# Expert blocks of 32 rows on four column groups, with a third set of expert weights and result buffers

## The chip, the core and the metric

The kernel runs on one core of a Trainium2 chip. Five engines work side by side: PE (TensorE, matmuls; PEld is its weight loads), DVE (VectorE), ACT (ScalarE), POOL (GpSimd, which here mainly issues DMAs) and SP (SyncE, which here only issues DMAs). They wait for each other through semaphores. The metric is the device time of one launch in microseconds, the median of several runs.

## The reference

Two layers. Each is a mixer (attention, retention, gates, an output projection) and then a mixture of 32 experts, which is all that the change touches:

```
h = rms_norm(x, norm_g)                          # 512 tokens x 1024
g_idx = argmax(softmax(h @ w_rg))                # one of 4 groups
e_w, e_idx = top_k(softmax((h @ w_re) of that group), 2)   # two of its 8 experts
for each expert e, for its tokens:
    y = (silu(h @ w_gate[e]) * (h @ w_up[e])) @ w_down[e]  # 1024->512, 1024->512, 512->1024
x = x + sum over the two experts of weight * y
```

All is float32. One expert's weights are three matrices of 2 MB (2048 KB), 6.29 MB together, so a layer reads 201 MB of them.

## The kernel before

In a layer the mixer runs as a fixed list of tiles (PLAN, with 21 weight chunks of 2 MB each that SP loads two ahead). After it the second normalisation makes hn, PE turns it to hT, and the router's logits (L718) go to DVE, which finds each token's two experts, the number of blocks of every expert (nblk) and each token's place in them.

Then comes the expert loop (Fori over pairs of experts, L845 to L881 on PE). An expert's tokens are cut into blocks of BLK = 64 rows; every expert has at least one block. For a block:

- gather (L828): PE multiplies a selection matrix of zeros and ones (sel, made by DVE at L1366 and L1370) with hn, which puts the block's 64 rows into PSUM. A result of 64 rows fills only half of the 128 columns of the array, so the 1024 columns of hn are sent as two halves, one through each column group (h = 0, 1), to partitions 0 to 63 and 64 to 127.
- ACT copies the rows (xrow, L1068), PE turns them (L837, four transposes), DVE copies them (L1380). This is done one block ahead.
- gate and up (L860): 8 steps of k with two column groups each. The last one raises u_full.
- ACT does silu (L1077), DVE multiplies (L1406), PE turns the activations (L867, two transposes), DVE copies (L1408).
- down (L877): 4 steps of k, two groups; the last one raises y_full. ACT copies the result (yrow, L1081), POOL writes it to DRAM (results_by_slot, L574) with two DMAs.

PE's order in the loop is: gate and up of this block, gather of the next, turn the activations, turn the next rows, down. The weights lie in two sets: set 0 (p = 0) in ring, set 1 in mix. SP (expert_weights, L456) refills gate and up of a set when u_full of the expert in it has come, and down when its y_full has come. Experts 0 and 1 are loaded during the last chunks of the mixer. There is one yrow, so ACT waits for the write of the block before (y_out).

After the loop POOL gathers each token's two results (L583), DVE adds them to X (L1104), and the next layer's mixer starts.

Of the kernel before, what the change touches and what calls it, by code (L numbers as in the profile page):

```python
# [16 lines left out]
F32 = mybir.dt.float32  # L17
# [4 lines left out]
ALU = mybir.AluOpType  # L22
# [3 lines left out]
P = 128  # L26
# [12 lines left out]
BLK = 64  # L39
# [11 lines left out]
          ("decay", RH * T), ("iota4", NT * NG), ("iota32", NE), ("group32", NE), ("iota64", BLK),  # L51
# [9 lines left out]
def shape_constants():  # L61
# [34 lines left out]
    put("iota64", np.arange(BLK, dtype=np.float32)[None, :].repeat(P, 0))  # L96
# [93 lines left out]
SLOT_MIX = [10, 10, 0]  # L190
SLOT_USES = [s + NE // 2 for s in SLOT_MIX] + [NE // 2] * 3

# [22 lines left out]
def program(nc, x, rel_bias, mix_norm, w_in, q_norm, k_norm, sinks, w_branch_a, w_branch_b, w_out,  # L215
# [5 lines left out]
    with ctx:  # L221
# [16 lines left out]
        hT = sb("hT", [P, KD, T])  # L238
        ring = sb("ring", [P, 3, 4096])
# [4 lines left out]
        rg = sb("rg", [P, 4, T])  # L244
# [6 lines left out]
        sq = sb("sq", [P, 2, T])  # L251
        rr = sb("rr", [P, T])
        rot = sb("rot", [P, 2, T])
# [5 lines left out]
        small = sb("small", [P, 160])  # L259

# [57 lines left out]
        xrow, yrow = hT[:, 0, :], hT[:, 1, :]  # L318
        xTe = hT[:, 2, :].rearrange("q (j h r) -> q j h r", j=4, h=2)
        act_s, act_g = hT[:, 3, 0:256], hT[:, 3, 256:512]  # L320
        act_T = hT[:, 4, 0:256].rearrange("q (j h r) -> q j h r", j=2, h=2)
        sel = PT[:, 0, :, :].rearrange("p a b -> p (a b)").rearrange("p (t s) -> p t s", t=NT)
        seq = [ST[:, 256 * k:256 * (k + 1)].rearrange("p (t s) -> p t s", t=NT) for k in range(2)]
        gate_up = [ring[:, 0:2, :], mix[:, 0:2, :]]

# [16 lines left out]
        over = ST[0:NE, 1104:1112]  # L342
# [9 lines left out]
        w_arr = [sem(f"w_arr{i}") for i in range(6)]  # L352
# [71 lines left out]
        y_out = sem("y_out")  # L424
# [14 lines left out]
        def _(sp):  # L439
# [8 lines left out]
            def expert_weights(l, e, p, which):  # L448

                s = 3 * p + which  # L450
                src = (w_gate, w_up, w_down)[which][bass.ds(l, 1), bass.ds(e, 1)]
                if which == 2:
                    dst, src = slot4[s], src.rearrange("a b (k q) n -> q (a b k) n", q=P)
# [4 lines left out]
            for l in range(DEPTH):  # L458


                sp.dma_start(gains[:, 0, :], mix_norm[bass.ds(l, 1), :].to_broadcast([P, D])).then_inc(gain_in, 16)
# [7 lines left out]
                sp.wait_ge(u_full, sp.snap(before_last) + 1)  # L469
# [25 lines left out]
                for e, w, ch in ((1, 1, NCH - 3), (1, 0, NCH - 3), (0, 1, NCH - 2), (0, 0, NCH - 1), (0, 2, NCH - 1),  # L495
# [8 lines left out]
                    expert_weights(l, e, e, w)  # L504
                sp.wait_ge(routed, l + 1)
                sp.sem_inc(passed_sp, 1)
                with sp.Fori(0, NE // 2 - 1) as i:
                    for p in range(2):

                        n = sp.value_load(nblk[0:1, bass.ds(i * 2 + p, 1)], min_val=1, max_val=8)  # L510
                        sp.reg_add(cnt, cnt, n)
                        c = sp.snap(cnt)
                        sp.wait_ge(u_full, c + 1)
                        expert_weights(l, i * 2 + (p + 2), p, 0)
                        expert_weights(l, i * 2 + (p + 2), p, 1)
                        sp.wait_ge(y_full, c + 1)
                        expert_weights(l, i * 2 + (p + 2), p, 2)
                n = sp.value_load(nblk[0:1, NE - 2:NE - 1], min_val=1, max_val=8)
                sp.reg_add(cnt, cnt, n)
                sp.reg_mov(before_last, cnt)  # L520
                n = sp.value_load(nblk[0:1, NE - 1:NE], min_val=1, max_val=8)
                sp.reg_add(cnt, cnt, n)
# [3 lines left out]
        def _(pl):  # L526
# [12 lines left out]
            for hh in range(2):  # L539
                skew = bass.AP(rel_dram.tensor, CHUNK - 1, [[NREL - 1, CHUNK], [CHUNK * NREL, HEADS], [1, BAND]])  # L540
                pl.dma_start(bias[CHUNK * hh:CHUNK * (hh + 1), :, :], skew).then_inc(bias_in, 16)
# [3 lines left out]
            for i in range(MAXBLK * BLK // P):  # L545

                pl.dma_start(ybuf[i * P:(i + 1) * P, :], zero).then_inc(y_out if i == 0 else zero_out, 16)
# [3 lines left out]
            pl.wait_ge(zero_out, 16 * (MAXBLK * BLK // P - 1))  # L551
            pl.wait_ge(y_out, 16)
            pl.sem_inc(zeroed, 1)
            for l in range(DEPTH):
# [12 lines left out]
                with pl.Fori(0, NE) as e:  # L567
                    nb = pl.value_load(nblk[0:1, bass.ds(e, 1)], min_val=1, max_val=8)
                    with pl.Fori(0, nb):
# [8 lines left out]
                c = pl.snap(cnt)  # L578
                pl.wait_ge(y_out, c * 32 + 16)
# [7 lines left out]
                for t in range(NT):  # L587
                    W(cmb, 2 * NT, 2 * t + 2)
                    pl.sem_inc(passed_pl, 1)
                    pl.dma_start(out[0, t * P:(t + 1) * P, :], X[:, t, :]).then_inc(out_st[t], 16)  # L590
                for t in range(NT):
# [6 lines left out]
        def _(pe):  # L598
# [10 lines left out]
            for l in range(DEPTH):  # L609
# [211 lines left out]
                def gather():  # L821
# [4 lines left out]
                    for t in range(NT):  # L826
                        for h in range(2):
                            ins = pe.matmul(bank[0][BLK * h:BLK * (h + 1), :], sel[:, t, :],  # L828
                                            hn[:, t, 512 * h:512 * (h + 1)], start=(t == 0), stop=(t == NT - 1),
# [3 lines left out]
                def turn_rows():  # L833
                    q = pe.snap(prep)
                    pe.wait_ge(row_done, q + 2)
                    for j in range(4):
# [8 lines left out]
                with pe.Fori(0, NE // 2) as i:  # L845
                    for p in range(2):
                        nb = pe.value_load(nblk[0:1, bass.ds(i * 2 + p, 1)], min_val=1, max_val=8)
                        with pe.Fori(0, nb):
                            c = pe.snap(cnt)
                            q = pe.snap(prep)  # L850
                            for s in (3 * p, 3 * p + 1):
                                base_use = SLOT_MIX[s] if p == 0 else 0
                                pe.wait_ge(w_arr[s], l * (16 * SLOT_USES[s]) + i * 16 + 16 * (base_use + 1))
                            pe.wait_ge(xt_done, q)


                            for k in range(KD):
                                for h in range(2):
                                    o = k * F + h * (F // 2)
                                    ins = pe.matmul(bank[2][BLK * h:BLK * (h + 1), :], xTe[:, k % 4, k // 4, :],  # L860
                                                    gate_up[p][:, :, o:o + F // 2],
                                                    start=(k == 0), stop=(k == KD - 1), skip_group_check=True)
                            ins.then_inc(u_full, 1)
# [579 lines left out]
```

## Time and profile before

| | us |
|---|---|
| median of 3 runs (2275.39 to 2276.6) | 2276.31 |
| the profiled execution, its own time | 2274.03 |
| its span, first to last instruction | 2272.4 |
| PE busy in the span | 2119.6 (93%) |
| first gather of the first layer's loop starts | 618.69 |
| last down of the first layer's loop starts | 1111.13 |
| first gather of the second layer's loop starts | 1741.00 |
| last down of the second layer's loop starts | 2233.64 |

The two expert loops are 44% of the span. The mean granted TensorE clock is 0.977 of full speed.

### The profile page before, as it was taken

How to read it: one execution, taken by the hardware profiler on the slowest of the kernel's cores; microseconds unless marked ns; L12 is line 12 of the kernel's file. 1: busy time of each engine (PE TensorE's matmuls, PEld its weight loads, DVE VectorE, ACT ScalarE, POOL GpSimd, SP SyncE). 2: the span in 40 equal slices, each digit the busy share in tenths (PEclk: the TensorE clock that was granted, in tenths of full speed). 3: DMA queues.
4: the chain of work that ended last, by engine and by line, in shares of the span. 5: the costliest groups of instructions: out<-in, count | busy, mean ns of one | idle time of the engine just before them, and what ended most of it. 6: DMA issues, size and time to landing. Idle time of an engine off the chain costs nothing. (4 is left out here: it accounts for less than half of the span.)

```text
span 2272.4 us, 29748 instructions
## 1 busy us (share of the span) xinstructions
PE 2119.6 (93%) x10294; PEld 1221.9 (54%) x10295; DVE 888.0 (39%) x1822; ACT 697.2 (31%) x1188; POOL 109.6 (5%) x195
## 2 busy tenths in 40 slices
PE   6999999999899999999679999999997999999993
PEld 4777677788633333333267776777885333333331
DVE  4685575435511111111348755834454111111112
ACT  3346644232211111111234476431322111111110
POOL 3000000000000000000200000000000000000002
PEclk9999999999899999999879999999998999999997
DMA  9622122225489999999912222221353999999994
GB/s 283 264 75 75 38 75 75 74 87 197 173 337 425 423 421 425 422 421 425 330 63 75 75 75 73 75 76 69 117 197 131 415 424 423 422 424 422 421 424 185
DMA packets 121661, 547.28 MB, mean 241 GB/s; under 512 B 16288, under 2 KB 18528, under 8 KB 105040
## 3 DMA queue, kind: packets, MB, share of 16 engines
q1 hardware_dynamic: 107168, 497.06, 54.5%
q0 software_dynamic: 14176, 49.09, 5.9%
q8 instruction: 50, 0.82, 0.1%
q14 instruction: 27, 0.22, 0.0%
q10 hardware_dynamic: 240, 0.09, 0.0%
HBM read 511.87 MB, written 36.44 MB: 241 GB/s over the span
## 5 line engine op out<-in xcount | busy, mean ns | idle before, releaser
L783 PE MATMUL bank<-hT_r,ring_r 128*128 128x512 f32 x1632 | 534.7, 401 | 13.4 <-DVE ring_r L1176 7.7
L783 PEld LDWEIGHTS bank<-hT_r,ring_r 128*128 128x128 f32 x1632 | 310.1, 190 | 95.0 <-issue 29.4
L783 PE MATMUL bank<-X_r,ring_r 128*128 128x512 f32 x816 | 321.1, 393 | 0.0
L1176 DVE TENSOR_TENSOR ring_r<-ring,ring_r 128x1024 fp32r<-128x1024 f32 x166 | 201.6, 1222 | 136.7 <-ACT ring_r L935 133.3
L1406 DVE TENSOR_TENSOR hT<-hT,bank 128x256 f32<-128x256 f32 x64 | 27.0, 421 | 569.6 <-ACT hT L1077 569.6
L828 PE MATMUL bank<-hn,PT 128*64 128x512 f32 x1056 | 242.8, 602 | 4.4 <-DVE PT L1370 4.4
L860 PE MATMUL bank<-ring,hT 128*64 128x512 f32 x1024 | 225.3, 592 | 1.9 <-DVE hT L1380 1.9
L860 PE MATMUL bank<-mix,hT 128*64 128x512 f32 x1024 | 225.2, 592 | 0.0
L935 ACT ACTIVATE ring_r<-ring 128x1024 fp32r<-128x1024 f32 x166 | 172.8, 1052 | 56.1 <-PE bank L783 35.4
L783 PEld LDWEIGHTS bank<-X_r,ring_r 128*128 128x128 f32 x816 | 155.3, 190 | 34.1 <-issue 3.6
L828 PEld LDWEIGHTS bank<-hn,PT 128*64 128x64 f32 x1056 | 77.3, 139 | 157.6 <-issue 155.2
L860 PEld LDWEIGHTS bank<-ring,hT 128*64 128x64 f32 x1024 | 74.2, 137 | 146.5 <-issue 146.5
L860 PEld LDWEIGHTS bank<-mix,hT 128*64 128x64 f32 x1024 | 73.6, 137 | 146.1 <-issue 146.1
L783 PE MATMUL bank<-ring_r,hT_r 128*128 128x512 f32 x384 | 133.3, 394 | 0.0
L1081 ACT ACTIVATE hT<-bank 128x512 f32<-128x512 f32 x64 | 38.2, 597 | 283.4 <-PE bank L877 283.4
L574 POOL DMA_DIRECT2D results_by_slot<-hT x128 | 67.6, 528 | 1054.6 <-ACT hT L1081 1019.8
L877 PE MATMUL bank<-ring,hT 128*64 128x512 f32 x512 | 116.9, 598 | 0.0
L877 PE MATMUL bank<-mix,hT 128*64 128x512 f32 x512 | 116.9, 598 | 0.0
L1077 ACT ACTIVATE hT<-bank 128x256 f32<-128x256 f32 x64 | 24.6, 384 | 284.1 <-PE bank L860 284.1
L1068 ACT ACTIVATE hT<-bank 128x512 f32<-128x512 f32 x66 | 39.4, 597 | 215.6 <-PE bank L828 215.6
L1408 DVE COPY hT<-bank 128x256 f32<-128x256 f32 x64 | 27.2, 425 | 189.1 <-PE bank L867 189.1
L783 PE MATMUL bank<-mix_r,ring_r 128*128 128x512 f32 x256 | 100.7, 394 | 0.0
(190 smaller groups left out, 2346.1 us busy)
## 6 DMA issues: line engine op xcount, KB each, us to landing
mix<-in_w_up SPq DMA_DIRECT2D x32, 2048.0 KB, 18.1
mix<-in_w_gate SPq DMA_DIRECT2D x32, 2048.0 KB, 13.7
ring<-in_w_up SPq DMA_DIRECT2D x32, 2048.0 KB, 17.9
ring<-in_w_gate SPq DMA_DIRECT2D x32, 2048.0 KB, 12.8
ring<-in_w_down SPq DMA_DIRECT2D x32, 2048.0 KB, 15.2
mix<-in_w_down SPq DMA_DIRECT2D x32, 2048.0 KB, 16.0
ring<-in_w_in SPq DMA_DIRECT2D x28, 2048.0 KB, 7.9
results_by_slot<-hT POOLq DMA_DIRECT2D x128, 128.0 KB, 6.3
```

The source lines that it names most:

```text
L574: pl.dma_start(ybuf[bass.ds(g * BLK, BLK), 512 * h:512 * (h + 1)], yrow[BLK * h:BLK * (h + 1), :]).then_inc(y_out, 16)
L783: ins = pe.matmul(ps[:, :], stationary, moving, start=first and j == 0, stop=last and j == 2)
L828: ins = pe.matmul(bank[0][BLK * h:BLK * (h + 1), :], sel[:, t, :], hn[:, t, 512 * h:512 * (h + 1)], start=(t == 0), stop=(t == NT - 1), sk ...
L860: ins = pe.matmul(bank[2][BLK * h:BLK * (h + 1), :], xTe[:, k % 4, k // 4, :], gate_up[p][:, :, o:o + F // 2], start=(k == 0), stop=(k == ...
L877: ins = pe.matmul(bank[4][BLK * h:BLK * (h + 1), :], act_T[:, k % 2, k // 2, :], slot4[s][:, k, h * 512:(h + 1) * 512], start=(k == 0), st ...
L935: ac.activation(hi, w, ACT.Copy).then_inc(hi_done, 1)
L1068: ac.activation(xrow, bank[0][:, :], ACT.Copy).then_inc(row_done, 1)
L1077: ac.activation(act_s, bank[2][:, 0:256], ACT.Silu).then_inc(sg_done, 1)
L1081: ac.activation(yrow, bank[4][:, :], ACT.Copy).then_inc(y_done, 1)
L1176: dv.tensor_tensor(w_r, w, hi.bitcast(F32), ALU.subtract).then_inc(lo_done, 1)
L1406: dv.tensor_tensor(act_g, act_s, bank[2][:, 256:512], ALU.mult).then_inc(ac_done, 1)
L1408: dv.tensor_copy(hT[:, 4, 0:256], bank[3][:, 0:256]).then_inc(aT_done, 1)
```

## The change

A block has 32 rows. A matmul with 32 stationary columns uses one of four column groups, so each step of k is four matmuls of 256 moving columns (h in range(NQ), NQ = 4) in place of two of 512. The number of blocks of an expert is its token count over 32, rounded up, at least one.

There is a third set of weights (SETS = 3): its gate lies where hT was, its up in two halves where rg and sq, rr, rot were, its down where kT, v0, v1 and bias were. Experts go round three sets. The small buffers that were in hT move to work, S and PT. There are three yrow, one per set, each with its own y_out semaphore. A block's result is written with four DMAs of 32 rows of 1 KB. Bias is loaded again for the second layer, the padding of kT is zeroed again, and the next layer's gains are loaded after expert 30 rather than ahead of that wait.

```
-BLK = 64
+BLK = 32
+NQ = P // BLK
+NB_MAX = T // BLK
...
+SETS = 3
+ROUNDS, REST = NE // SETS, NE % SETS
...
                 for e, w, ch in (
-                                 (1, 1, NCH - 3), (1, 0, NCH - 3), (0, 1, NCH - 2), ...
+                                 (2, 2, NCH - 3), (1, 1, NCH - 3), (1, 0, NCH - 3), (0, 1, NCH - 2), ...
...
+                sp.wait_ge(hn_done, (l + 1) * 2 * NT)
+                expert_weights(l, 2, 2, 1)
+                sp.wait_ge(rt_full, l * 3 + 1)
+                expert_weights(l, 2, 2, 0)
                 sp.wait_ge(routed, l + 1)
...
+                def follow(done, e, p):
+                    n = sp.value_load(nblk[0:1, done], min_val=1, max_val=NB_MAX)
+                    sp.reg_add(cnt, cnt, n)
+                    c = sp.snap(cnt)
+                    sp.wait_ge(u_full, c + 1)
+                    expert_weights(l, e, p, 0)
+                    expert_weights(l, e, p, 1)
+                    sp.wait_ge(y_full, c + 1)
+                    expert_weights(l, e, p, 2)
+                with sp.Fori(0, ROUNDS - 1) as i:
+                    for p in range(SETS):
+                        follow(bass.ds(i * SETS + p, 1), i * SETS + (p + SETS), p)
...
                             for k in range(KD):
-                                for h in range(2):
-                                    o = k * F + h * (F // 2)
-                                    ins = pe.matmul(bank[2][BLK * h:BLK * (h + 1), :], xTe[:, k % 4, k // 4, :],
-                                                    gate_up[p][:, :, o:o + F // 2],
+                            for h in range(NQ):
+                                ins = pe.matmul(bank[2][BLK * h:BLK * (h + 1), 0:256], xTe[:, k % 2, k // 2, :],
+                                                gate_up_columns(p, k, h),
                                                 start=(k == 0), stop=(k == KD - 1), skip_group_check=True)
...
-                            for j in range(2):
-                                ins = pe.transpose(bank[3][:, j * P:(j + 1) * P], act_g[:, j * P:(j + 1) * P],
-                                                   C("ident"))
+                        pe.transpose(bank[3][:, 0:P], act_g, C("ident")).then_inc(at_full, 1)
...
-                        for h in range(2):
-                            pl.dma_start(ybuf[bass.ds(g * BLK, BLK), 512 * h:512 * (h + 1)],
-                                         yrow[BLK * h:BLK * (h + 1), :]).then_inc(y_out, 16)
+                        for h in range(NQ):
+                            pl.dma_start(ybuf[bass.ds(g * BLK, BLK), 256 * h:256 * (h + 1)],
+                                         yrow[p][BLK * h:BLK * (h + 1), :]).then_inc(y_out[p], 16)
...
+                if l + 1 < DEPTH:
+                    load_bias()
...
-                        ac.wait_ge(y_out, c * 32 + 16)
-                        ac.activation(yrow, bank[4][:, :], ACT.Copy).then_inc(y_done, 1)
+                        ac.wait_ge(y_out[p], w * (16 * NQ) + 16)
+                        ac.activation(yrow[p], bank[4][:, 0:256], ACT.Copy).then_inc(y_done, 1)
```

On PE, the body of the loop for an expert of set 0, before (names: ring holds the weights, hT the turned rows and activations, PT the selection):

```order
L860 MATMUL bank<-ring,hT 64x512 x16
L823 ISA
L828 MATMUL bank<-hn,PT 64x512 x8
L865 REGISTER_ALU
L867 MATMUL bank<-cst,hT 128x128 x2
L834 ISA
L837 MATMUL bank<-cst,hT 128x128 x4
L839 ISA
L877 MATMUL bank<-ring,hT 64x512 x8
```

The same body now (S holds the turned rows, PT the selection and activations, work the gathered rows):

```order
L924 MATMUL bank<-ring,S 32x256 x32
L884 ISA
L889 MATMUL bank<-hn,PT 32x256 x16
L929 REGISTER_ALU
L930 MATMUL bank<-cst,PT 128x128
L895 ISA
L898 MATMUL bank<-cst,work 128x128 x2
L900 REGISTER_ALU
L936 MATMUL bank<-ring,PT 32x256 x16
```

The order of the steps is the same; each has twice as many matmuls of half the columns, and half as many transposes.

On SP, from the last chunk of the mixer (in_w_out) to the first wait of the loop, before:

```order
L493 DMA ring<-in_w_out 128x8x512 x2
L456 DMA mix<-in_w_up 128x4096
L456 DMA mix<-in_w_gate 128x4096
L456 DMA ring<-in_w_up 128x4096
L456 DMA ring<-in_w_gate 128x4096
L456 DMA ring<-in_w_down 128x4x1024
L456 DMA mix<-in_w_down 128x4x1024
```

The same stretch now (wide and down_62 are the third set):

```order
L522 DMA ring<-in_w_out 128x8x512 x2
L485 DMA down_62<-in_w_down 128x4x1024
L485 DMA mix<-in_w_up 128x4096
L485 DMA mix<-in_w_gate 128x4096
L485 DMA ring<-in_w_up 128x4096
L485 DMA ring<-in_w_gate 128x4096
L485 DMA ring<-in_w_down 128x4x1024
L485 DMA mix<-in_w_down 128x4x1024
L476 DMA wide<-in_w_up 128x2048
L477 DMA wide<-in_w_up 128x2048
L485 DMA wide<-in_w_gate 128x4096
```

Down of the third set stands ahead of the six loads, its up and gate stand behind them and ahead of the loop.

## Rows read from the trace of the kernel before

**Rows 1.** The page's 40 slices of the span: busy tenths of PE and DMA.

```profile
PE   6999999999899999999679999999997999999993
DMA  9622122225489999999912222221353999999994
```

**Rows 2.** Stretches: length, busy us of PE, PEld, DVE, ACT, POOL, granted clock, DMA share, GB/s.

```profile
618.00:634.00 16.00, 13.60 (x54) 4.99 (x56) 3.38 (x14) 1.88 (x2) 0.00 (x0) 0.84 0.01 2
700.00:800.00 100.00, 98.03 (x462) 33.63 (x460) 17.96 (x47) 19.05 (x26) 7.38 (x14) 1.00 1.01 423
```

**Rows 3.** Timeline of one expert on PE: start, duration, engine, line, what, idle before.

```profile
1053.66 7.04 PE L860 MATMUL bank<-ring,hT 128*64 128x512 f32 x32
...
1060.53 3.60 PE L828 MATMUL bank<-hn,PT 128*64 128x512 f32 x16
...
1064.07 0.44 PE L867 MATMUL bank<-cst,hT 128*128 128x128 f32 x2
...
1064.83 0.66 PE L837 MATMUL bank<-cst,hT 128*128 128x128 f32 x4 [0.33 <-ACT hT L1068]
...
1065.42 3.65 PE L877 MATMUL bank<-ring,hT 128*64 128x512 f32 x16
...
1068.90 7.04 PE L860 MATMUL bank<-mix,hT 128*64 128x512 f32 x32
```

**Rows 4.** DMA issues from 640 to 700 us: count, KB each, median us to landing.

```profile
ring<-in_w_gate SPq DMA_DIRECT2D x2, 2048.0 KB, 10.0
```

**Rows 5.** The same and the write queue's share from 1000 to 1060 us.

```profile
q0 software_dynamic: 359, 0.99, 4.1%
...
ring<-in_w_gate SPq DMA_DIRECT2D x2, 2048.0 KB, 16.4
...
results_by_slot<-hT POOLq DMA_DIRECT2D x8, 128.0 KB, 6.8
```

**Rows 6.** Timeline of the first layer's way into the loop, all engines.

```profile
599.03 0.33 SPq L456 DMA_DIRECT2D ring<-in_w_gate  x1
...
601.39 2.08 DVE L1134 SCALAR_TENSOR_TENSOR hn<-X,small,rg 128x1024 f32<-128x1024 f32 x1
...
608.21 0.31 DVE L1327 COPY ST<-bank 128x144 f32<-128x144 f32 x1 [3.24 <-PE bank L718]
...
618.69 5.91 PE L828 MATMUL bank<-hn,PT 128*64 128x512 f32 x16 [2.18 <-DVE PT L1370]
...
626.97 7.09 PE L860 MATMUL bank<-ring,hT 128*64 128x512 f32 x32 [1.01 <-DVE hT L1380]
...
634.26 0.37 SPq L456 DMA_DIRECT2D ring<-in_w_gate  x1
```

**Rows 7.** A stretch in which PE has nothing to do, columns as in rows 2.

```profile
611.00:614.00 3.00, 0.00 (x0) 0.00 (x0) 2.69 (x10) 0.00 (x0) 0.00 (x0) 0.50 1.03 412
```

**Rows 8.** Timeline of the loops' ends, the second gather and its refill.

```profile
1111.13 3.65 PE L877 MATMUL bank<-mix,hT 128*64 128x512 f32 x16
...
1741.00 4.53 PE L828 MATMUL bank<-hn,PT 128*64 128x512 f32 x10 [2.21 <-DVE PT L1370]
...
1756.79 0.36 SPq L456 DMA_DIRECT2D ring<-in_w_gate  x1
...
2233.64 3.65 PE L877 MATMUL bank<-mix,hT 128*64 128x512 f32 x16
```

**Rows 9.** Weight loads of gate and up, 700 to 1000 us: busy us, mean ns.

```profile
L860 PEld LDWEIGHTS bank<-ring,hT 128*64 128x64 f32 x320 | 23.0, 137 | 45.7 <-issue 45.7
```

**Rows 10.** The page's groups: DVE's product, once per block.

```profile
L1406 DVE TENSOR_TENSOR hT<-hT,bank 128x256 f32<-128x256 f32 x64 | 27.0, 421 | 569.6 <-ACT hT L1077 569.6
```

**Rows 11.** Loads of 256 B rows, then of 2 KB rows, columns as rows 2.

```profile
1104.00:1106.00 2.00, 2.00 (x12) 0.72 (x10) 0.00 (x0) 0.00 (x0) 0.00 (x0) 1.00 1.16 244
1114.00:1116.00 2.00, 0.78 (x4) 0.00 (x0) 0.00 (x0) 1.08 (x2) 0.00 (x0) 1.00 1.02 391
```

**Rows 12.** The first refill after DMA stood still, 620 to 660 us.

```profile
ring<-in_w_gate SPq DMA_DIRECT2D x1, 2048.0 KB, 7.6
```

More of the change, by code:

```diff
@@ L188 @@
 assert BRA - 5 >= FIRST_R + UNITS + 2
-SLOT_MIX = [10, 10, 0]
-SLOT_USES = [s + NE // 2 for s in SLOT_MIX] + [NE // 2] * 3
+SETS = 3
+ROUNDS, REST = NE // SETS, NE % SETS
+SLOT_MIX = [10, 10, 0] + [0] * 6
+SLOT_USES = [m + ROUNDS + (s // 3 < REST) for s, m in enumerate(SLOT_MIX)]
 def chunk_use(ch):
@@ L259, in program @@
         small = sb("small", [P, 160])
+        work = sb("work", [P, 1024])
         AA = sb("AA", [P, NT, NE], BF16)
@@ L341, in program @@
         starts = ST[0:NE, 1072:1104]
-        over = ST[0:NE, 1104:1112]
+        over = ST[0:NE, 1104:1104 + NB_MAX]
         const_in = sem("const_in")
@@ L351, in program @@
         gain2_in = sem("gain2_in")
-        w_arr = [sem(f"w_arr{i}") for i in range(6)]
+        w_arr = [sem(f"w_arr{i}") for i in range(9)]
+        up3_arr = sem("up3_arr")
         kv_arr = sem("kv_arr")
@@ L423, in program @@
         y_done = sem("y_done")
-        y_out = sem("y_out")
+        y_out = [sem(f"y_out{p}") for p in range(SETS)]
         y_in = [sem(f"y_in{t}") for t in range(NT)]
@@ L566, in _, with write_results @@
                 pl.reg_mov(glob, 0)
-                with pl.Fori(0, NE) as e:
-                    nb = pl.value_load(nblk[0:1, bass.ds(e, 1)], min_val=1, max_val=8)
+                def write_results(done, p):
+                    nb = pl.value_load(nblk[0:1, done], min_val=1, max_val=NB_MAX)
                     with pl.Fori(0, nb):
@@ new lines, in expert, with arrived @@
+                def expert(done, i, p):
+                    nb = pe.value_load(nblk[0:1, done], min_val=1, max_val=NB_MAX)
+                    with pe.Fori(0, nb):
+                        c = pe.snap(cnt)
+                        q = pe.snap(prep)
+                        def arrived(s):
+                            pe.wait_ge(w_arr[s], i * 16 + (16 * l * SLOT_USES[s] + 16 * (SLOT_MIX[s] + 1)))
+                        arrived(3 * p)
+                        arrived(3 * p + 1)
+                        if p == 2:
+                            pe.wait_ge(up3_arr, i * 16 + (16 * l * SLOT_USES[7] + 16))
+                        pe.wait_ge(xt_done, q)
+                        for k in range(KD):
+                            for h in range(NQ):
+                                ins = pe.matmul(bank[2][BLK * h:BLK * (h + 1), 0:256], xTe[:, k % 2, k // 2, :],
+                                                gate_up_columns(p, k, h),
+                                                start=(k == 0), stop=(k == KD - 1), skip_group_check=True)
+                        ins.then_inc(u_full, 1)
+                        gather()
+                        pe.wait_ge(ac_done, c + 1)
+                        pe.transpose(bank[3][:, 0:P], act_g, C("ident")).then_inc(at_full, 1)
+                        turn_rows()
+                        arrived(3 * p + 2)
+                        pe.wait_ge(aT_done, c + 1)
+                        for k in range(KF):
+                            for h in range(NQ):
+                                ins = pe.matmul(bank[4][BLK * h:BLK * (h + 1), 0:256], act_T[:, k, :],
+                                                slot4[(2, 5, 6)[p]][:, k, h * 256:(h + 1) * 256],
+                                                start=(k == 0), stop=(k == KF - 1), skip_group_check=True)
+                        ins.then_inc(y_full, 1)
+                        pe.reg_add(cnt, cnt, 1)
@@ L884, in _ @@
+                with pe.Fori(0, ROUNDS) as i:
+                    for p in range(SETS):
+                        expert(bass.ds(i * SETS + p, 1), i, p)
+                for e in range(ROUNDS * SETS, NE):
+                    expert(slice(e, e + 1), e // SETS, e % SETS)
         @block.scalar
@@ L895, in _ @@
             ac.reg_mov(prep, 0)
+            written = [ac.alloc_register(f"ac_written{p}") for p in range(SETS)]
+            for p in range(SETS):
+                ac.reg_mov(written[p], 0)
             for l in range(DEPTH):
```

173 lines of the change are left out of this document (90 added, 83 removed).

## The prediction

> **What bounds the kernel now.** I read the 40 slices first, then a table of stretches, then one expert in the timeline, then the landing times. The slices [rows 1] show two long plateaus with PE at 9 and DMA at 9 together; these are the expert loops, one per layer, and everything between the plateaus is left alone by the change but for its ends. Inside a plateau PE is busy 98.03 of 100 us, and the 16 DMA engines have a share of 1.01 at 423 GB/s [rows 2]: both look full, so the question is which one has the last word. The timeline of one expert [rows 3] says PE: gate and up start at 1053.66 and the next expert's at 1068.90, 15.24 us later, made of 6.87 (gate and up), 3.54 (gather), 0.76 (turning the activations and the wait for ACT's copy), 0.59 (turning the rows) and 3.48 (down), with no wait for weights. But DMA is only a step behind: a gate load took 10.0 us from issue to landing early in the loop [rows 4] and 16.4 late [rows 5]. Between the middles of the two stretches (670 and 1030 us) lie 360/15.24 = 23.6 experts, so the backlog grows by 0.27 us per expert and DMA's own period is 15.51 us. Result writes take 4.1% of the engines [rows 5], 0.62 us per expert, so one expert's weights (6.29 MB) cost 14.9 us; 6.29 MB at 423 GB/s gives the same. PE is the bound by 2% too little to matter if only PE were made faster: past 0.3 us per expert DMA becomes the bound. The gain must come from when the DMA stream starts, how many experts it still has to bring, and what is left after the last byte.
>
> **PE's blocks.** The routing, worked out from the reference with its own inputs, gives 32 blocks of 64 in each layer (the trace has 64 in all [rows 10]) and 47 and 49 blocks of 32. Expert 0 has one block in the first layer and two in the second; expert 31 has two in both, expert 30 one. A block of 32 sends half the columns through each of four column groups. If four groups run at once as two do now, the three matmul parts halve: 3.44 + 1.77 + 1.74. Turning activations loses one of two transposes, but the wait for ACT's copy stays, about 0.45; turning rows 0.30. Sum 7.7 us per block. PE then has 47 x 7.7 = 362 and 49 x 7.7 = 377 us per layer, DMA at least 29 x 14.9 = 432: DMA ends last, with PE idle in holes.
>
> A group's rate is the unknown. Four groups give 0.43 us per k step from matmul time (6.87/16). Eight weight loads also fall in a step; the 64-column ones now cost 23.0/320 = 0.072 us each [rows 9], which bounds the step from above at 0.58 if they don't overlap and don't shrink with half the columns. That is a block of 7.7 + 16 x 0.15 = 10.1 us. I take 0.43, because the pairs now overlap fully (6.87 us for 8 pairs) and weight loads hide behind them.
>
> **Start of the loop.** Before, weights of experts 0 and 1 are in flight at 599 and done near 616; DMA then stands still (share 0.01 from 618 to 634 [rows 2]) until SP may refill at 634.26 [rows 6]. The third set fills this: its down weights ride in the earlier gap, up follows the last normalisation (601.39), gate the router's logits (608.21) [rows 6], and at 423 GB/s these 4.2 MB land near 626. They queue behind experts 0 and 1 and so hold nothing up. The first gather (5.91 us at the half clock [rows 6]) halves to about 3.4, ACT's copy, two transposes and DVE's copy take 1.6 instead of 2.4, so gate and up start 5.0 us after the gather starts instead of 8.3; they then last 3.5 to 7.0 us, since the granted clock is 0.50 in 611 to 614 [rows 7] and averages 0.84 over 618 to 634 [rows 2], some 5 us of which are at half. I put the refill 9.8 us after the gather's start (8.5 to 11), where it is 15.57 now. In the first layer that is 628.5. In the second, expert 0's second block (7.7) comes first: 1741.00 + 17.5 = 1758.5, against 1756.79 now [rows 8].
>
> **The stream.** From the refill: 2.6 us of start and landing (a first load of 2 MB landed in 7.6 us [rows 12], 5.0 of it transfer), 29 experts x 14.9 = 432.1, and result writes. A block's writes now move 131 KB in rows of 1 KB instead of 262 KB in rows of 2 KB. Rows of 2 KB pass at 391 GB/s, rows of 256 B at 244 [rows 11]; so 0.31 (today's price per byte) to 0.54 us a block. I take 0.35, near the 2 KB row: 45 x 0.35 = 15.8 and 47 x 0.35 = 16.4. Last weights: 628.5 + 450.5 = 1079.0 and 1758.5 + 451.1 = 2209.6.
>
> **Behind the last byte.** Expert 31's gate and up are in 5 us before its down. PE has waited, so its clock is likely half at first: gate and up 5.4 us, gather 1.8, turning 0.75, down 1.75, then the second block 7.7: 12.4 us after the last byte (10.5 if the clock stays up, 16 if it stays down longer). The loops end at 1091.4 and 2222.0, where the last down matmuls end at 1114.8 and 2237.3 now (start plus 3.65) [rows 8]. Writing the last block costs POOL two more issues (1.1 us), less 0.2 for a shorter copy. Gains: 22.5 and 14.4, together 36.9 us.
>
> **What costs nothing, and under which cover.** The loads of the next layer's gains and first chunk wait for expert 30 as the chunk did; they queue behind expert 31's weights and land some 8 us after the last byte, under PE's 12.4; if the tail is short they cost up to 2 us. Reloading the bias adds two POOL issues and 1 MB long before the first attention step. Zeroing kT is one short DVE step while DVE waits for gathered results. POOL's issues take 7.38/14 = 0.53 us each [rows 2], four per block 2.1 of 7.7 us. ACT now waits for a set's earlier result write only where an expert has two blocks: about 9 us against 7.7, so the copy is 1.4 us late, which the next gate and up (3.4) hide. If PE were the bound, that cover would go.
>
> **The clock.** In this trace the granted clock is 0.50, the lower of its two levels (1.2 of 2.4 GHz), where PE stands still before the loop [rows 7], and it comes back during the first gather [rows 2]. PE will now stand still behind one-block experts, and each such hole can cost some 2 us of half-speed work at the next expert; even 20 per layer are 40 us, against 105 us that PE has to spare (467 from first gate to loop end, less 362). So the sum takes 2 us once, in the tail. The Trainium skill, "TensorE: Matmul & The Clock Gate", section "HAM oscillation — how this bites in real kernels", describes just such a loop, whose waits for DMA make every step start cold, and counts it as a heavy loss; by that rule alone a dense loop that turns into one with holes is a bad trade. The trace agrees that standing still drops the clock; that the loss reaches the end of the program here, no row shows.
>
> **Rivals.** (1) Slower: only two groups run at a time. A block of 32 then costs what one of 64 does, 15.24, and there are half as many again: 47 and 49 of them end 225 and 255 us later than now, about 2755 us. For it: the trace has no four groups anywhere. Against: pairs overlap without loss. It decides from the point where a block costs over 10.2 us (1114.8 - 623.7 over 47; 10.0 in the second layer). (2) Weight loads bind: 10.1 us a block, PE-bound, loops end near 1098 and 2241: about 2265 us, still faster. (3) The loop of three experts and twice the matmuls no longer stays in PE's instruction store, and each jump back waits for a fetch. Priced like a result write's landing (6.8 us under full queues [rows 5]), 10 jumps per layer hide in PE's spare 105 us; with the 15 to 17 inner jumps it is 170 to 184 us per layer, 150 too many in all: about 2390 us. Against: today's loop jumps back after every second expert, and PE is still busy 98 of 100 us [rows 2]. The Trainium skill, "Runtime: NRT & Kernel Launch", section "Instruction fetch mechanics", gives PE room for 2048 instructions and says that a taken branch out of the window stalls for a fetch; some 800 instructions in the new loop would fit, so by it (3) doesn't happen. No run here shows that.
>
> **How the numbers follow.** Against the profiled execution: 2274.0 - 36.9 = 2237.1; against the median, 2276.3 - 36.9 = 2239.4, and I say 2239. Chances: forecast 0.77, (1) 0.07, (2) 0.07, (3) 0.04, something else 0.05. Bounds of the forecast: result writes -4 to +17, refill -2 to +2, tail -4 to +7, and 1% of DMA rate 4 us per layer; mostly not together, so 2218 to 2262, with (2) just outside. A measurement of this kernel can tell about 0.2%, 4.6 us, from no change. Faster 0.82, same 0.04, slower 0.14.
>
> **What would show it.** Right: in the loop DMA share stays near 1.0 at 420 to 425 GB/s from the first refill to the last load; PE waits for DMA before gate and up in most experts and is busy about 80%; a two-block expert repeats every 7.7 us; the refill comes near 628 in the first layer. Wrong: PE dense again (a block over 9.9 us), a DMA share with holes in the loop, result writes with a share over 7%, or a clock of 0.50 over whole experts.

## The result, and the profile after

The changed kernel takes 2238.95 us (median of 4 runs, 2236.66 to 2242.33) where the kernel before took 2275.85 beside it: a ratio of 0.9839, interval 0.9822 to 0.9856, or 36.9 us less. The profiled execution took 2238.03 us, with a span of 2236.4 against 2272.4.

The page's slices, which answer to [rows 1]: busy tenths of PE and DMA. On the plateaus PE falls from 9 to between 6 and 9, and DMA stays at 9.

```profile
PE   6999999999897987896489999999997998977773
DMA  9422122224699999999822221121455999999994
```

Three stretches inside the first loop; columns as in [rows 2].

```profile
700.00:800.00 100.00, 91.06 (x1493) 53.51 (x1485) 20.06 (x80) 18.31 (x39) 21.84 (x44) 0.97 1.01 421
800.00:900.00 100.00, 78.21 (x1167) 44.91 (x1163) 16.02 (x63) 11.60 (x28) 17.87 (x36) 0.88 1.02 423
900.00:1000.00 100.00, 89.44 (x1477) 54.33 (x1473) 19.50 (x77) 16.92 (x38) 23.47 (x48) 0.98 1.02 422
```

PE's 98 busy us of 100 have become 78 to 91, and the bytes flow as before, 421 to 423 GB/s. Between 800 and 900 us the granted clock averages 0.88, so part of the work there ran at the lower level, and the stream lost nothing by it (423 GB/s).

One expert with two blocks on PE (timeline), which answers to [rows 3].

```profile
633.80 3.66 PE L924 MATMUL bank<-mix,S 128*32 128x256 f32 x64
637.25 1.94 PE L889 MATMUL bank<-hn,PT 128*32 128x256 f32 x32
639.12 0.33 PE L930 MATMUL bank<-cst,PT 128*128 128x128 f32 x1
639.68 0.44 PE L898 MATMUL bank<-cst,work 128*128 128x128 f32 x2 [0.24 <-ACT work L1136]
640.05 1.93 PE L936 MATMUL bank<-mix,PT 128*32 128x256 f32 x32
641.80 3.64 PE L924 MATMUL bank<-mix,S 128*32 128x256 f32 x64
```

From start to start: gate and up 3.45, gather 1.87, the two turnings with the wait for ACT's copy 0.93, down 1.75; a block repeats every 8.0 us. The DMA issues from 700 to 1000 us (columns as in [rows 5]) show that gate loads now take 27 to 33 us from issue to landing, where they took 10 to 16:

```profile
q0 software_dynamic: 3968, 4.07, 3.9%
...
ring<-in_w_gate SPq DMA_DIRECT2D x7, 2048.0 KB, 27.4
...
wide<-in_w_gate SPq DMA_DIRECT2D x6, 2048.0 KB, 32.9
...
results_by_slot<-work POOLq DMA_DIRECT2D x128, 32.0 KB, 5.0
```

128 writes are 32 blocks, and 3.9% of 300 us is 0.37 us of all 16 DMA engines per block. The waits from 640 to 1070 us say what PE stands still for (us in total, times, longest). In 13 of the 29 experts that start there, gate and up wait for weights.

```profile
PE bank L924 <- DMA ring<-in_w_up: 30.9, 6, 7.2
...
PE bank L924 <- DMA mix<-in_w_up: 15.1, 3, 5.3
PE bank L898 <- ACT work L1136: 10.3, 43, 0.2
PE bank L924 <- DMA wide<-in_w_up: 10.3, 4, 4.7
```

The ends, from the timelines: the first gather and gate/up of layer 0, the first refill, the last expert's first gate/up and last down of layer 0, the gather and the refill of layer 1, the last down. They answer to [rows 6] and [rows 8].

```profile
618.30 3.64 PE L889 MATMUL bank<-hn,PT 128*32 128x256 f32 x32 [1.92 <-DVE PT L1448]
624.11 5.27 PE L924 MATMUL bank<-ring,S 128*32 128x256 f32 x64 [0.97 <-DVE S L1458]
629.62 0.36 SPq L485 DMA_DIRECT2D ring<-in_w_gate  x1
...
1074.40 5.35 PE L924 MATMUL bank<-mix,S 128*32 128x256 f32 x64 [4.58 <-DMA mix<-in_w_up]
1090.32 1.93 PE L936 MATMUL bank<-mix,PT 128*32 128x256 f32 x32
1719.03 3.64 PE L889 MATMUL bank<-hn,PT 128*32 128x256 f32 x32 [1.81 <-DVE PT L1448]
1736.58 0.35 SPq L485 DMA_DIRECT2D ring<-in_w_gate  x1
2199.25 1.93 PE L936 MATMUL bank<-mix,PT 128*32 128x256 f32 x32
```

The loop of layer 0 ends at 1092.25 (1114.78 before), that of layer 1 at 2201.18 (2237.29). From its gather on, layer 1 takes 482.15 us where it took 496.29.

### The profile page after: what moved, and what is told of

It reads as the page before. It is cut to its first block and busy times, and to the rows that moved or that the text cites. A ratio compares the mean times of both kernels' runs of the same rounds, so it can differ in the third digit from the quotient of the medians.

```text
span 2236.4 us, 47745 instructions
## 1 busy us (share of the span) xinstructions
PE 1959.5 (88%) x18418; PEld 1361.7 (61%) x18419; DVE 883.3 (39%) x2047; ACT 651.2 (29%) x1249; POOL 230.7 (10%) x445
## 5 line engine op out<-in xcount | busy, mean ns | idle before, releaser
L625 POOL DMA_DIRECT2D results_by_slot<-work x384 | 190.7, 497 | 898.0 <-ACT work L1151 843.7
L889 PE MATMUL bank<-hn,PT 128*32 128x256 f32 x3136 | 192.0, 384 | 3.7 <-DVE PT L1448 3.7
L924 PE MATMUL bank<-mix,S 128*32 128x256 f32 x2176 | 140.0, 415 | 44.7 <-DMA mix<-in_w_up 44.7
L924 PE MATMUL bank<-ring,S 128*32 128x256 f32 x1984 | 129.4, 419 | 44.3 <-DMA ring<-in_w_up 39.8
L924 PE MATMUL bank<-wide,S 128*32 128x256 f32 x1984 | 127.1, 413 | 32.9 <-DMA wide<-in_w_up 32.9
L889 PEld LDWEIGHTS bank<-hn,PT 128*32 128x32 f32 x3136 | 113.9, 111 | 61.5 <-issue 4.7
L924 PEld LDWEIGHTS bank<-mix,S 128*32 128x32 f32 x2176 | 83.5, 119 | 97.4 <-issue 66.1
L924 PEld LDWEIGHTS bank<-ring,S 128*32 128x32 f32 x1984 | 76.6, 120 | 95.1 <-issue 68.5
L924 PEld LDWEIGHTS bank<-wide,S 128*32 128x32 f32 x1984 | 75.1, 119 | 82.5 <-issue 54.8
L1151 ACT ACTIVATE work<-bank 128x256 f32<-128x256 f32 x96 | 36.9, 384 | 255.4 <-PE bank L936 216.3
L1243 DVE RECIPROCAL rr<-rr 128x512 f32<-128x512 f32 x20 | 67.1, 3353 | 53.4 <-ACT rr L986 53.4
```

Of the source, the lines that this page charges most:

```text
L625: pl.dma_start(ybuf[bass.ds(g * BLK, BLK), 256 * h:256 * (h + 1)], yrow[p][BLK * h:BLK * (h + 1), :]).then_inc(y_out[p], 16)
L889: ins = pe.matmul(bank[0][BLK * h:BLK * (h + 1), 0:256], sel[:, t, :], hn[:, t, 256 * h:256 * (h + 1)], start=(t == 0), stop=(t == NT - 1) ...
L924: ins = pe.matmul(bank[2][BLK * h:BLK * (h + 1), 0:256], xTe[:, k % 2, k // 2, :], gate_up_columns(p, k, h), start=(k == 0), stop=(k == KD ...
L1151: ac.activation(yrow[p], bank[4][:, 0:256], ACT.Copy).then_inc(y_done, 1)
L1243: link(dv.reciprocal(rr[:, :], rr[:, :]))
```

## The experiments

**Is the weight stream what ends last, and was it not before?** In the next two, the refills inside the loops bring only the first three of the four parts of w_down, so the last part is stale; nothing else is left out.

```diff
-                    expert_weights(l, e, p, 2)
+                    expert_weights(l, e, p, 2, 3)      # of KF = 4 parts
...
```

> The changed kernel, but every refill inside the expert loops brings only three of the four parts of w_down (1.5 MB in place of 2 MB; the fourth part stays as an earlier expert left it, so that part of the results is not the right expert's). Theory (the DMA stream ends last): at 14.9 us per 6.29 MB, 0.52 MB are 1.24 us, and 29 refills of a layer 36 us. PE needs 47 x 8.0 = 376 us, the stream still 396 and the writes, so almost all of it shows: 2239 - 72 = 2167, up to 2185 where the two-block experts that open the second layer make DMA wait for PE. Rival (PE or the chain around it ends last in the changed kernel too): no change, 2239.

Measured 2169.92 us (2167.98 to 2170.09), ratio 0.9536 (0.952 to 0.9552): 69 us less than the changed kernel, of 72 that the bytes are worth. PE still waits for DMA (37 us from 640 to 1040 us), and a gate load still takes 23.5 to 28.4 us to land. The stream ends last.

> The kernel before, with the same smaller refills (three of four parts of w_down, so that part of the results is not the right expert's). Theory (PE ends last by 0.3 us per expert): no change, 2274 to 2277, and a gate load's landing time no longer grows through the loop. Rival (DMA was the bound before as well, and the gain came from the third set alone): 30 refills a layer x 1.24 us, 2276 - 74 = 2202.

Measured 2274.56 us, ratio 0.9998 (0.9989 to 1.0008): the same bytes taken away, and nothing moves. Its stretches and a gate load's landing from 1000 to 1060 us:

```profile
700.00:800.00 100.00, 97.69 (x460) 33.59 (x458) 18.55 (x48) 19.44 (x27) 7.24 (x14) 1.00 1.00 397
...
ring<-in_w_gate SPq DMA_DIRECT2D x2, 2048.0 KB, 8.0
```

The landing stays at 8.0 us (7.9 from 640 to 700 us), where it had grown to 16.4 [rows 5]: the backlog that the prediction inferred from the growth is gone. The DMA share, however, still reads 1.00, though the engines bring less in the same time, 397 GB/s in place of 423. A share of 1.0 was thus no sign of which engine binds; the landing times show whether the stream keeps up.

In the kernel before it did not quite keep up. By the prediction's own numbers DMA needs 15.51 us per expert and PE 15.24, so the stream is the slower of the two; PE ends last only because the lead of two sets of weights just lasts to the end of the loop. The last up load of layer 0, issued at 1076.57, lands 22.1 us later, 0.7 us before the last expert's gate and up need it (kernel before, DMA issues and timeline):

```profile
mix<-in_w_up SPq DMA_DIRECT2D x1, 2048.0 KB, 22.1
...
1099.38 7.04 PE L860 MATMUL bank<-mix,hT 128*64 128x512 f32 x32
```

In layer 1 the load issued at 2199.09 takes 22.4 us, and gate and up start at 2221.89: 0.4 us to spare.

**What is each half of the change worth?** First two sets of weights in place of three, with blocks of 32 rows (the loads of the third set ahead of the loop go too):

```diff
-SETS = 3
+SETS = 2
...
```

> Blocks of 32 and all else of the changed kernel, but two sets of weights as before. Theory: the refill comes as early as in the changed kernel, but 30 experts instead of 29 have to be streamed after it: 14.9 us more per layer, 2239 + 30 = 2269 (2264 to 2274). DMA does not wait for PE in between, since an expert's last gate and up come 3.5 or 11.5 us after its weights and the next expert still keeps DMA busy for 15. Rival A (a third set brings nothing, the smaller blocks everything): 2239. Rival B (with two sets two-block experts starve DMA): above 2280.

Measured 2262.2 us (2260.13 to 2264.3), ratio 0.9942 (0.9925 to 0.9958). The third set is worth 23 us here, not 30. The refill comes at 628.81, 11.4 us after the gather's start, where the changed kernel has 11.3. The loop ends 13.0 us later in layer 0 and, from its gather on, 15.4 later in layer 1, about one expert's weights each (14.9). In layer 0 the tail takes part of it back: here the last expert's gate and up ran at the full clock (in layer 1 at 5.35 us again). The spans of the two profiled executions differ by 26.0; the rest, 2.4 us, lies between and behind the loops, and why those stretches are shorter stays open.

```profile
1089.10 3.66 PE L918 MATMUL bank<-mix,S 128*32 128x256 f32 x64 [3.56 <-DMA mix<-in_w_up]
```

Then three sets with blocks of 64 rows on two column groups and one result buffer, as before the change (the small buffers, copies and result writes change with the size):

```diff
-BLK = 32
+BLK = 64
...
```

> Three sets of weights as in the changed kernel, but blocks of 64 rows on two column groups with one result buffer, as in the kernel before: the sets alone, without the smaller blocks. Theory: with blocks of 64 rows TensorE needs 15.24 us per expert (the kernel before repeats at that) and the stream 14.9 + 0.35, about as much, so that TensorE decides in the loops and a third set has nothing to hide: 2276 less at most the few us that an earlier first refill gives, 2270 to 2279. Rival: the third set brings the gain by itself, since loads run further ahead: 2246, which is 2276 less the 23 us of the run with two sets plus the 7 us that its prediction named more.

Measured 2272.84 us (2270.27 to 2275.17), ratio 0.9993 (0.9984 to 1.0002). PE is busy 97.7 of 100 us, an expert repeats every 15.24 us (704.38 to 719.62), and no weight load is waited for.

```profile
700.00:800.00 100.00, 97.71 (x460) 33.66 (x462) 18.56 (x48) 12.89 (x22) 7.41 (x14) 1.00 1.01 423
```

So the smaller blocks alone give some 13 us, the third set alone nothing that can be told from 0.2%, and both together 37: a set more pays only once PE is no longer the bound.

**Do four column groups run at once, and from where does PE decide?** Gate and up sent for groups 0 and 1 over all k, then for 2 and 3:

```diff
-                        for k in range(KD):
-                            for h in range(NQ):
+                        for pair in range(2):
+                          for k in range(KD):
+                            for h in (2 * pair, 2 * pair + 1):
```

> The changed kernel with another order of the same gate and up matmuls: column groups 0 and 1 for all eight steps of k, then groups 2 and 3, so at most two groups are at work at a time. Theory (four groups at once is what makes a block 8.0 us): gate and up take 6.9 instead of 3.45 us, a block 11.45, PE passes DMA: 47 x 11.45 = 538 us from 624 puts the first loop's end at 1164 instead of 1092, 49 x 11.45 the second's 85 us later: 2239 + 157 = 2396 (2380 to 2405). Rival (the order does not matter, two groups at a time were enough): 2239.

Measured 2320.65 us (2319.24 to 2322.85), ratio 1.0199 (1.0182 to 1.0216). The direction holds, the size doesn't: a block takes 10.73 us (645.32 to 656.05), not 11.45. The timeline shows why.

```profile
645.32 5.60 PE L925 MATMUL bank<-mix,S 128*32 128x256 f32 x58
650.55 0.41 PE L889 MATMUL bank<-hn,PT 128*32 128x256 f32 x2
650.75 0.39 PE L925 MATMUL bank<-mix,S 128*32 128x256 f32 x2
650.79 0.39 PE L889 MATMUL bank<-hn,PT 128*32 128x256 f32 x2
...
656.05 4.33 PE L925 MATMUL bank<-wide,S 128*32 128x256 f32 x45
```

The gather's first matmuls start at 650.55, about 1 us before the last ones of gate and up (651.19 plus 0.39): the two phases run side by side for that time. That the gather's first groups are free while gate and up still use the last two is the likely reason; the rows do not name the groups. With 47 and 49 blocks of 10.7 us PE needs 503 and 524 us, 35 and 48 more than the changed kernel's loops take from the first gate to the last down; 2239 + 83 is 2322. No wait for DMA is left on PE in the two loops.

The gather sent in pairs instead, a smaller step in the same direction:

```diff
-                    for t in range(NT):
-                        for h in range(NQ):
+                    for pair in range(2):
+                      for t in range(NT):
+                        for h in (2 * pair, 2 * pair + 1):
```

> The changed kernel, with the gather's matmuls sent in pairs of column groups (groups 0 and 1 for all eight row tiles, then 2 and 3), as the gate/up matmuls were in the run that came to 2320.65. There a phase of 3.45 us grew by 2.7 us and not by 3.45; by the same ratio (0.78) the gather of 1.9 us grows by about 1.4 us, and a block takes 8.0 + 1.4 = 9.4 us. Theory: in the loops the weight stream ends last, at 14.9 us per expert and 0.37 us of writes per block, 15.4 us for the mean of 1.5 blocks, while TensorE would need 1.5 x 9.4 = 14.1 us; so the longer block is hidden but for the first refills (+2 us a layer, two blocks each with 1.4 us more) and the last expert (+2 us a layer): 2239 + 2 to 10 us, 2241 to 2249, and TensorE waits for weights less long. Rival: the time follows TensorE's block, and every one of the 96 blocks shows its 1.4 us: 2239 + 96 x 1.4 = 2373.

Measured 2246.77 us (2245.55 to 2248.91), ratio 0.988 (0.9865 to 0.9895). The gather grew by 0.88 us (2.82 where it was 1.94), a block to 8.88 us, not 9.4 (635.41 to 644.29): 96 x 0.88 = 84 us more work on PE, of which 8 show. Layer 0 ends 2.95 us later (1095.20). Layer 1 takes 8.4 us more from its gather on, and most of it is lost at the head, where experts 0 to 2 have two blocks each and hold their buffers for 17.8 us: the refill comes 2.5 us later after the gather, and then the stream is short of orders and moves 361 GB/s where the changed kernel moves 406, some 5 us of 50.

```profile
1750.00:1800.00 50.00, 48.38 (x722) 28.17 (x718) 10.59 (x42) 8.44 (x19) 10.30 (x21) 1.00 0.93 361
```

**Is one result buffer enough?** All blocks write from one buffer:

```diff
-        xrow, yrow = work[:, 0:256], [work[:, 256 * (p + 1):256 * (p + 2)] for p in range(SETS)]
...
+                    p = 0        # for yrow[p] and y_out[p], on ACT and POOL
```

> The changed kernel with one result buffer in place of three: ScalarE may copy the results of a block out of PSUM only when the write of the block before has landed. The trace of the changed kernel shows a block every 8.0 us and a write that lands some 5 to 9 us after its issue, with four issues of 0.5 us each ahead of that. Theory: a write that takes less than the 8 us is out in time, and one that is late is only waited for by ScalarE's copy, which TensorE's next gather, gate/up and activations do not need; with the weight stream ending last, nothing shows: 2239 (2236 to 2243). Rival: ScalarE's queue is in order, so a late copy of results holds the copy of the next block's rows, and the block grows to write time plus copies, some 11 us; then by the run of 2320.65 with its 10.73 us per block the time is about 2330.

Measured 2243.3 us (2240.31 to 2245.99), ratio 0.987 (0.9855 to 0.9885), just past the upper edge of what was expected (2243) and overlapping the changed kernel's runs. The waits from 640 to 1070 us:

```profile
ACT work L1150 <- DMA results_by_slot<-work: 187.0, 32, 8.2
...
PE bank L929 <- DVE PT L1483: 14.7, 13, 2.1
```

ACT's idle time is put down to the write of the block before 32 times (26.4 us in 6 with three buffers). The rival's mechanism does occur, in small: 13 times PE waits for the late activations, up to 2.1 us and 14.7 in all, where the changed kernel does so once, for 1.8. An expert with two blocks still repeats every 8.0 us at the loop's start (633.25, 641.25), and the stream covers the rest; the 4.4 us between the medians are not told apart by these ranges.

**What does the clock cost at the ends?** Matmuls that nobody reads, where PE stands still before it matters: six after the router's logits, two before the first gather, four before the last expert.

```diff
+                def keep_warm(count):
+                    for _ in range(count):
+                        pe.matmul(bank[7][:, :], C("ident"), hn[:, 0, 0:512], start=True, stop=True)
```

> The changed kernel with matmuls that nobody reads put where TensorE waits idle: six after the router's logits and two before the first gather (both layers), four before the last expert's gate/up wait. In the changed kernel the stretch 616 to 626 us ran at a granted clock of 0.50: the first gather took 3.64 us in place of 1.9, the first gate/up 5.27 in place of 3.45; the last expert's gate/up took 5.35 in both layers. Theory: TensorE decides at these three places alone, and the clock there is set by the idle time ahead of them. Layer 0: refill 1.7 + 1.8 = 3.5 us earlier, and the tail 1.9 shorter; layer 1 (its first gate/up took 3.66 already, its gather starts at 0.69 clock): 0 to 1 and 1.9. Sum 7.3 to 8.3: about 2231 (2228 to 2235). Rival: the stretch is decided by something other than TensorE (the lists of tokens at its head, the last bytes at its end), and the clock gives nothing: 2239.

Measured 2227.03 us (2225.92 to 2228.01), ratio 0.9795 (0.9782 to 0.9808), the fastest version: 11.9 us under the changed kernel, and 1 below the range expected. Timeline and a stretch:

```profile
616.09 1.93 PE L894 MATMUL bank<-hn,PT 128*32 128x256 f32 x32
...
620.19 3.66 PE L929 MATMUL bank<-ring,S 128*32 128x256 f32 x64 [1.22 <-DVE S L1465]
...
624.09 0.36 SPq L485 DMA_DIRECT2D ring<-in_w_gate  x1
...
1069.23 3.66 PE L929 MATMUL bank<-mix,S 128*32 128x256 f32 x64 [0.98 <-issue]
```

```profile
616.00:626.00 10.00, 8.05 (x132) 4.92 (x131) 2.57 (x15) 2.31 (x4) 0.00 (x0) 1.00 0.94 357
```

The stretch has a granted clock of 1.00 where the changed kernel's has 0.50 (616 to 624). The first gather takes 1.93 in place of 3.64 us, the first gate/up 3.66 in place of 5.27, and the last expert's the same. Between fixed points of the two profiled runs: from the turning of the last normalised rows (L799) at 603.01 (here 601.56) to the refill 4.1 us less, from there to the last down 1.3, in layer 1 gather to refill 1.8 and refill to last down 1.5: 8.6 us, near the 7.3 to 8.3 expected. The other 3.5 us of the two spans' difference (12.1) lie, but for 0.3, in stretches without such a matmul, and why they are shorter stays open.

The same without the four matmuls before the last expert:

```diff
-                    if e == NE - 1:
-                        keep_warm(4)
```

> The run of 2227.03 without the four matmuls ahead of the last expert: idle matmuls are left at the head of the loops alone. Its trace had the last expert's first gate/up at 3.66 us in place of 5.35 in both layers, and from first refill to last down 461.3 and 463.1 us where the changed kernel has 462.6 and 464.6. Theory: the tail gives 1.3 + 1.5 = 2.8 us and the head the rest: 2227.0 + 2.8 = 2230 (2228 to 2232). Rival: the last expert's gate/up is hidden (the last bytes of w_down land 4.6 us after its start), and the head gives all: 2227.

Measured 2230.8 us (2229.77 to 2233.42), ratio 0.9807 (0.9794 to 0.9821): the tail's matmuls are worth 3.8 us, the head's the rest. Against the run with them, the stretches from refill to last down grow from 461.3 to 462.8 and from 463.1 to 465.6, together 4.0 us (2.8 was expected). The last expert's gate and up are slow again:

```profile
1070.45 5.35 PE L929 MATMUL bank<-mix,S 128*32 128x256 f32 x64 [4.01 <-DMA mix<-in_w_up]
```

The rival, that the last bytes cover the tail, does not fit: no run of the one is as fast as the slowest of the other. The six idle matmuls after the router's logits took 7.1 us in this profiled execution where they took 5.4 in the other: the granted clock was 0.57 from 607 to 611 us, though PE was busy all that time. So idle matmuls do not hold the clock in every execution.

The kernel before with the head's matmuls:

```diff
+                keep_warm(6)     # after the router's logits
+                keep_warm(2)     # ahead of the first gather
...
```

> The kernel before with the same idle matmuls at the head of the loops (six after the router's logits, two ahead of the first gather). There TensorE decides through both loops, so what the first gather gains is gained for good: 5.91 to 3.6 us in layer 0 and 6.25 to 3.6 in layer 1, and 0.3 us each in the small matmuls ahead of it; its first gate/up took 7.09 us already, as every later one. Theory: 2274.35 - 2.6 - 3.0 = 2269 (2267 to 2271). Rival: the change in the run of 2227.03 came from the refill alone, which the kernel before has hidden behind TensorE's work, so nothing shows here: 2274.

Measured 2271.01 us (2269.28 to 2271.96), ratio 0.9983 (0.9974 to 0.9992): 3.6 us less than the kernel before in the same runs, not 5.6. Timeline of the two heads:

```profile
618.21 3.61 PE L806 MATMUL bank<-hn,cst 128*128 128x512 f32 x4
621.75 3.65 PE L834 MATMUL bank<-hn,PT 128*64 128x512 f32 x16
...
1739.78 1.98 PE L806 MATMUL bank<-hn,cst 128*128 128x512 f32 x4
1742.11 3.65 PE L834 MATMUL bank<-hn,PT 128*64 128x512 f32 x16 [0.35 <-DVE PT L1376]
```

Both gathers take 3.65, but in layer 0 the idle matmuls themselves ran slow (3.61 us for what takes 1.98) and held the gather up by about 1 us: PE had no pause left before it. The gap from logits to gather is 11.6 us (610.12 to 621.75) where it was 10.7.

## Why the prediction was right, and where it missed

**Which engine ends last: right, and shown.** Fewer bytes shorten the changed kernel by 69 us and the kernel before by nothing. The backlog read from two landing times (10.0 and 16.4 us) was a true sign; it vanished with the bytes. The sentence drawn from it was the wrong way round, though: PE was not the bound "by 2%" with 0.3 us per expert to give. DMA was the slower by 0.27 us per expert, and PE ended last by a margin of 0.7 and 0.4 us at the last up loads. The forecast did not use that room, since it took DMA as the bound once the blocks are small.

**Four groups at once: right.** Gate and up start 3.45 us before the gather, 0.43 us per k step as forecast, so neither rival (1) nor (2) came. The block is 8.0 us, not 7.7: the two turnings cost 0.93, where 0.75 was taken, and the gather 1.87 for 1.77. Next to nothing of it reaches the end, as the run with 8.88 us per block shows by the 8 us that it lost out of 84. One sum of rival (1) is off: 1114.8 - 623.7 over 47 is 10.4 us, not 10.2. The run with 10.73 us per block bears out the corrected point: it lies 0.3 us above 10.4 in the first layer and 0.7 above 10.0 in the second, 47 x 0.3 + 49 x 0.7 is about 48 us over the kernel before, and it measured 45.

**The refill of layer 0: missed by 1.1 us.** It came at 629.62, 11.3 us after the gather's start and not 9.8, just past the bound of 11. The step that failed is the term for the first block: from the gather's start to gate and up were 5.8 us, not 5.0, and from there to the refill 5.5, not 4.8. The prediction counts some 5 us at the half clock, as in the kernel before, where the clock comes back within the first gather (first line, 622 to 624 us, clock 0.68). In the changed kernel the gather is over after 3.64 us, PE pauses twice, and the clock comes back only within gate and up, some 9 us after the gather's start (the other two lines, clocks 0.65 and 1.00; columns as in [rows 2]):

```profile
622.00:624.00 2.00, 2.00 (x8) 0.61 (x6) 0.00 (x0) 0.00 (x0) 0.00 (x0) 0.68 0.00 0
...
626.00:628.00 2.00, 2.00 (x31) 1.05 (x26) 0.00 (x0) 0.00 (x0) 0.00 (x0) 0.65 0.02 8
628.00:630.00 2.00, 2.00 (x44) 1.23 (x40) 0.25 (x1) 0.28 (x1) 0.00 (x0) 1.00 0.00 0
```

In layer 1 the same stretch gave 17.55 for 17.5 forecast: there the clock was back for gate and up (3.66), which made up for a second block of 8.0 in place of 7.7.

**The stream: right.** The last load of w_down of layer 0 was issued at 1044.16 and landed 35.6 us later, and the rate drops there:

```profile
1078.00:1079.00 1.00, 1.00 (x24) 0.74 (x20) 0.00 (x0) 0.00 (x0) 0.00 (x0) 1.00 1.04 407
1079.00:1080.00 1.00, 1.00 (x25) 0.71 (x20) 0.00 (x0) 0.20 (x1) 0.00 (x0) 1.00 1.15 306
```

From the refill to the last weight byte, near 1079.5, are 449.9 us for 450.5 forecast; in layer 1 (issued at 2152.97, landed after 35.6) they are 452.0 for 451.1. A block's writes cost 0.37 us for 0.35.

**Behind the last byte: right.** 1092.25 less 1079.5 is 12.8 us for 12.4. The clock was half at first (5.35 for 5.4 forecast).

**The sum: right, its exact hit luck.** The last down ends 22.5 us earlier in layer 0, where 23.4 was forecast (1114.8 less 1091.4), and 14.1 earlier in layer 1, measured from its gather, where 15.3 was forecast. Behind each loop the forecast takes 0.9 us off for the longer write of the last block; what these stretches lost is 0.6 us in layer 0, up to the second gather, and 0.1 in layer 1, up to the end. In layer 0 the last copy waits for the write of the block before until 1093.37, 1.1 us after the last down; the prediction hid such waits under the next gate and up, which the last block does not have. So the spans differ by 36.0 where 36.9 was forecast. That the medians differ by 36.9 to the digit is luck: the runs of the changed kernel alone spread over 5.7 us.

**The signs named beforehand: most came.** The stream held 421 to 423 GB/s. PE was busy 86 of 100 us from 700 to 1000 us, more than the 80 named, and it waited for weights in 13 of 29 experts, not in most.

**The clock: right that holes in the loop are hidden, too simple that it takes 2 us once.** With PE kept at work before three places the kernel took 11.9 us less, of which 8.6 are traced to those places: 5.8 at the heads and 2.8 in the tails. The Trainium skill ("TensorE: Matmul & The Clock Gate", "HAM oscillation — how this bites in real kernels") counts cold starts behind waits for DMA as a heavy loss. The trace agrees that the next step starts slow (gate and up in 5.35 us in place of 3.66, after a wait of 4.58 for DMA). In the loop's middle the loss does not reach the end, as the stream stays at 423 GB/s with the clock at 0.88. At the ends, where PE decides, it does.

**Instruction store, rival (3): did not come.** The waits inside the loop name no fetch, the DMA queues from 700 to 1000 us hold none, and each block repeats at 8.0 us when its weights are there. The Trainium skill ("Runtime: NRT & Kernel Launch", "Instruction fetch mechanics") gives PE room for 2048 instructions, more than this loop's some 800, and the trace agrees in that no fetch shows.

## What to carry to other kernels

Where two engines both look full, take work from one of them alone: the end moves for the one that binds. A load's landing time that grows through the loop tells beforehand that the stream is the slower one, even while the other still ends last on a lead that runs out; a busy share of 1.0 does not. Once a stream binds, cut what lies before its first byte and behind its last; work in its middle has room, here 84 us for the price of 8. There the clock matters most, because the engine has just stood still and the granted clock was 0.50: a few idle matmuls ahead of it paid, most where a pause was left to hold them.

## What was not expected of the hardware

Issuing a load can hold up SP itself (timeline of SP, changed kernel):

```profile
658.17 0.38 SPq L485 DMA_DIRECT2D down<-in_w_down  x1
...
679.10 10.90 SPq L485 DMA_DIRECT2D wide<-in_w_gate  x1
```

The same instruction takes 0.33 us early in the loop (653.79) and 10.90 us here. The loads issued from 658.17 on take 22 to 36 us to land, so seven of them are still on their way then; that SP waits for these is likely, and no run varies it. The stream goes on at 419 GB/s from 679 to 690 us, so nothing is lost here, but anything else behind it on SP would wait as long.

Matmuls of two phases that follow each other can overlap on PE, as the run with gate and up in pairs shows for about 1 us per block: the block took 10.73 us where the sum of its phases was 11.45.
